# RWKV feature units inside the input projection, modulation columns inside the recurrence

## What was changed

The stage `rwkv_features` is gone. Its work becomes the class `RwkvFeatures`, woven into the feat block of the projection by `Aside`; its modulation columns become the class `Modulation`, woven into the latent recurrence as a second neighbour beside `Lru`.

- The tiles of the projection are taken in the order `TILE_ORDER`: the 15 RWKV tiles first (the three `lora` tiles, then r, k, v of each column tile), the others after. Weight tiles are loaded and split in halves of 8 row tiles; loops are written out. The output buffer is single.
- From tile 16 on each tile has 12 turns; PE takes one after every 12 matmuls. Features are made in 24 units x: 6 slices s of 192 tokens, in each the 4 column tiles j. A unit has 14 pieces, so 24 x 14 + 1 pieces meet 28 x 12 turns: one piece per turn.
- All `up` weights are loaded at once; o is double by direction; the w and a products of both directions are issued one behind the other.
- `Lru` has one PSUM bank, which makes room for `md_acc`.

```diff
+class RwkvFeatures:
+    SL = 192
+    NS = T // SL
+    PER = 14
+    PIECES = PER * NS * NJ_A + 1
...
+    def sync(self, sp):
+        for dst, name in ((self.mu, "rw_mu"), (self.par, "rw_par"), (self.bd, "bd_ones"), (self.up, "rw_up")):
+            sp.dma_start(dst[:], d[name]).then_inc(self.par_in, 16)
...
+                if v == 3:
+                    sp.wait_ge(self.mix_s.sem, self.mix_s.at("b2", x))
+                    if j + 1 < NJ:
+                        load_rkv(s, j + 1)
...
+                if v == 11:
+                    store(0, s, j, x)
+                if v == 13:
+                    store(1, s, j, x)
...
+    def tensor(self, pe):
+        pe.wait_ge(self.par_in, 64)
+        for s, j, x in self.units():
+            mm = lambda b, n, lhs, rhs: pe.matmul(self.bank[b][:, n * SL:(n + 1) * SL], lhs, rhs, start=True, stop=True)
+            for v in range(self.PER):
+                if v == 3:
+                    pe.wait_ge(self.lora_act, 2 * (s + 1))
...
+                    for r in range(2):
+                        last = mm(r, 0, self.up[half[r], 0, cols], self.lora[half[r], 0])
+                    self.pe_s.done(last, "w")
+                    for r in range(2):
+                        last = mm(r, 1, self.up[half[r], 1, cols], self.lora[half[r], 1])
+                    self.pe_s.done(last, "a")
+                if v == 6:
+                    pe.wait_ge(self.act_s.sem, self.act_s.at("sq", x))
+                    self.pe_s.done(mm(0, 0, self.bd[:], self.t1[:]), "ss")
+                    self.pe_s.done(mm(1, 0, self.up[:, 2, cols], self.lora[:, 2]), "g")
+                if v == 10:
+                    pe.wait_ge(self.dve_s.sem, self.dve_s.at("bsum", x))
+                    pe.wait_ge(self.act_s.sem, self.act_s.at("root", x))
+                    self.pe_s.done(mm(0, 0, self.bd[:], self.t1[:]), "bonus")
+                yield
...
+    def scalar(self, act):
+                if v == 4:
+                    act.wait_ge(self.pe_s.sem, self.pe_s.at("a", x))
...
+                    for r in range(2):
+                        done(act.activation(self.sg[:, r], part(r, 0), ACT.Sigmoid, bias=col(r)), f"sg{r}")
...
+                    done(act.activation(self.t1[:], self.kk[:], ACT.Square), "sq")
+                if v == 7:
+                    act.wait_ge(self.pe_s.sem, self.pe_s.at("ss", x))
+                    done(act.activation(self.t1[:], part(0, 0), ACT.Sqrt), "root")
...
+                if v == 8:
+                    powers(0)
+                if v == 11:
+                    powers(1)
...
+    def vector(self, dve):
+                if v == 8:
+                    act_at("root")
+                    done(dve.tensor_scalar(t1[:], t1[:], 1e-12, None, ALU.max), "floor")
+                    at("floor")
+                    done(dve.reciprocal(t1[:], t1[:]), "rec")
+                    at("rec")
+                    done(dve.tensor_tensor(kk[:], kk[:], t1[:], ALU.mult), "kkn")
+                if v == 9:
+                    at("kkn")
+                    dve.wait_ge(self.pool_s.sem, self.pool_s.at("weighed", x))
+                    done(dve.tensor_scalar(t1[:], sm[:, 0:SL], col(6), None, ALU.mult), "bsum")
...
+HALF = KT // 2
+TILE_ORDER = [F_WD, F_AD, F_GD] + [n + j for j in range(D_A // P) for n in (F_R, F_K, F_V)] + list(range(F_XB, FT))
+RWKV_TILES = F_XB
...
+            SLOTS = 12
+            first = RWKV_TILES + 1
+
+            def aside(program):
+                return Aside(program, other.PIECES, (FT - first) * SLOTS)
...
+            @block.tensor
+            def _(pe):
+                side = aside(other.tensor(pe))
+                for n in range(FT):
+                    for part in range(2):
+                        pe.wait_ge(low, 2 * n + part + 1)
...
+                        for g in range(NSEG):
...
+                                if t % 4 == 3 and n >= first:
+                                    side.turn()
...
+class Modulation:
+    WIDE, RING, GROUPS = QUAD * MW, 5, 4
+    PIECES = 1 + GROUPS * KT + 1
...
+    def tensor(self, pe):
+        pe.wait_ge(self.cond_silu, 1)
+        yield
+        for u in range(self.GROUPS * KT):
...
+            pe.wait_ge(self.slab_in[u % self.RING], 16 * (u // self.RING + 1))
+            for g in range(QUAD):
+                last = pe.matmul(self.acc[32 * g:32 * g + 32, :], self.sil[:, k, :], self.slab[:, u % self.RING, g * MW:(g + 1) * MW],
+                                 start=k == 0, stop=k == KT - 1, tile_position=(0, 32 * g))
+            last.then_inc(self.used, 1)
+            yield
...
-                    if w >= 2:
-                        pe.wait_ge(self.gated, w - 1)
-                    pe.matmul(self.bank[w % 2][:, 0:SEG], self.gates[:, (0, 2, 1, 3)[n], :], self.xc[:, j % 2, q * SEG:(q + 1) * SEG],
+                    if w:
+                        pe.wait_ge(self.gated, w)
+                    pe.matmul(self.bank[:, 0:SEG], self.gates[:, (0, 2, 1, 3)[n], :], self.xc[:, j % 2, q * SEG:(q + 1) * SEG],
...
-        run("rs", TC // RC, TS // RC, Lru)
+        run("rs", TC // RC, TS // RC, (Lru, Modulation))
...
-STAGES = (modulation, projection, rwkv_features, rwkv_recurrence, rwkv_output, ssd, output_projection, moe, final_norm)
+STAGES = (modulation, projection, rwkv_recurrence, rwkv_output, ssd, output_projection, moe, final_norm)
```

More of the change, by code:

```diff
@@ L313, in _ @@
             @block.sync
             def _(sp):
[L315 to L322, removed]
+                side = aside(other.sync(sp))
+                sp.wait_ge(low, 1)
+                raw_load(sp, 2)
+                for n in range(FT):
+                    for part in range(2):
+                        u = 2 * n + part
+                        if u + 3 < 2 * FT:
+                            sp.wait_ge(low, u + 2)
+                            raw_load(sp, u + 3)
+                        for _ in range(SLOTS // 2):
+                            if n >= first:
+                                side.turn()
@@ L324, in _ @@
+                side.finish()
             @block.scalar
             def _(act):
[L326 to L355, removed]
+                side = aside(other.scalar(act))
@@ L357, in _ @@
+                split(0)
+                for n in range(FT):
+                    for slot in range(SLOTS):
+                        if slot % 6 == 0:
+                            split(2 * n + slot // 6 + 1)
+                        if slot == 2 and n:
+                            store(n - 1)
+                        if n >= first:
+                            side.turn()
+                side.finish()
+                store(FT - 1)
+                act.wait_ge(out_done, 16 * FT)
             @block.vector
@@ new lines, in _ @@
+                split(0)
+                for n in range(FT):
+                    for slot in range(SLOTS):
+                        if slot % 6 == 0:
+                            split(2 * n + slot // 6 + 1)
+                        if n >= first:
+                            side.turn()
+                side.finish()
+            @block.gpsimd
+            def _(pool):
+                side = aside(other.gpsimd(pool))
+                for n in range(first, FT):
+                    for slot in range(SLOTS):
+                        side.turn()
+                side.finish()
@@ L453, in __init__ @@
         self.fin, self.finT = s.sb("fin", [P, 2, NJ]), s.sb("finT", [2 * NJ, P])
-        self.bank = [s.ps(f"bank{i}") for i in range(2)]
+        self.bank = s.ps("bank")
         self.par_in, self.pads, self.sp_done = s.sem("par_in"), s.sem("pads"), s.sem("sp_done")
```

790 lines of the change are left out of this document (414 added, 376 removed).

## The computation

```python
mod = silu(cond) @ w_mod + b_mod                       # 6 x 2048 columns, two conditions
h   = x * (1 + sc1) + sh1                              # 128 context and 1024 latent tokens, 2048 wide
f_a, xb, gb, z, xbc, dt_f, dt_b = split(h @ w_in)      # 5528 columns, the first 1920 are RWKV's
# RWKV features, elementwise over tokens but for the shift
f = u + mu * (0.5 * (u[t-1] + u[t+1]) - u)
r, k, v, wd_f, wd_b, ad_f, ad_b, gd = split(f)
g  = sigmoid(gd) @ g_up
kk = normalised per head (k * k_k)
for d in (forward, backward):
    w = exp(-0.606531 * sigmoid(w0[d] + tanh(wd) @ w_up[d]))
    a = sigmoid(a0[d] + ad @ a_up[d])
    kd = k * (1 + (a - 1) * k_a)
    y, s_fin = wkv7_scan(r, w, kd, v, kk, a, s0[d])    # the recurrence
    bonus += sum(r * kd * r_k)
```

## The kernel as it stood

| | us |
|---|---|
| median of 3 runs (5320.96 to 5327.24) | 5324.62 |
| the profiled execution | 5324.72 |
| its span on the core | 5323.0 |
| projection, feat block: first matmul to the next stage | 214.60 to 1316.94 |
| features stage | 1316.94 to 1694.66 |
| recurrence, context part with its loads | 1694.66 to 1793.29 |
| recurrence, latent part | 1793.29 to 2410 |

### Its profile

One profiled execution on the slowest core, in us unless ns is written; L12 is line 12 of the kernel. 1 busy time (PEld: TensorE's weight loads), 2 busy tenths in 40 slices (PEclk: granted clock), 3 DMA queues, 4 the chain that ended last, 5 costly groups with the idle time before them and its releaser, 6 DMA issues. The chain is left out here.

```text
span 5323.0 us, 87271 instructions
## 1 busy us (share of the span) xinstructions
PE 4268.0 (80%) x38736; PEld 3342.1 (63%) x38736; DVE 2439.8 (46%) x2312; ACT 1553.5 (29%) x1654; POOL 514.2 (10%) x298
## 2 busy tenths in 40 slices
PE   4599999998444789992265699974999999999990
PEld 1599999998112688881154344463777777777760
DVE  2410010010664355454665232327666666666667
ACT  0111111110221254450222100012555555555540
POOL 0200000000132111111010000000010100101003
PEclk7799999999666899996556899976999999999995
DMA  8522222221776222223521631144888888988876
GB/s 317 186 73 62 62 73 63 62 73 41 283 285 230 62 56 73 56 48 110 158 80 36 225 112 67 70 150 159 290 299 295 295 298 294 304 291 297 295 240 244
DMA packets 560198, 893.45 MB, mean 168 GB/s; under 512 B 147123, under 2 KB 323663, under 8 KB 533375
## 3 DMA queue, kind: packets, MB, share of 16 engines
q1 hardware_dynamic: 517708, 794.76, 43.9%
q10 hardware_dynamic: 32964, 56.31, 2.8%
q0 software_dynamic: 9216, 37.75, 2.8%
HBM read 745.15 MB, written 143.58 MB: 167 GB/s over the span
## 5 line engine op out<-in xcount | busy, mean ns | idle before, releaser
L2615 DVE TENSOR_TENSOR ex_lo<-moe_raw,ex_hi 128x2048 fp32r<-128x2048 f32 x384 | 879.7, 2291 | 417.0 <-ACT ex_hi L2551 416.8
L2551 ACT ACTIVATE ex_hi<-moe_raw 128x2048 fp32r<-128x2048 f32 x384 | 735.4, 1915 | 578.3 <-PE ex_bank L2493 351.6
L379 PE MATMUL feat_acc<-proj_hH,feat_wH 128*128 128x384 f32 x2112 | 706.5, 335 | 12.6 <-DVE feat_wL L362 12.6
L379 PE MATMUL feat_acc<-proj_hL,feat_wH 128*128 128x384 f32 x2112 | 706.3, 334 | 0.0
L379 PE MATMUL feat_acc<-proj_hH,feat_wL 128*128 128x384 f32 x2112 | 706.2, 334 | 0.0
L362 DVE TENSOR_TENSOR feat_wL<-proj_raw,feat_wH 128x2048 fp32r<-128x2048 f32 (+1 forms) x44 | 99.0, 2253 | 962.1 <-ACT feat_wH L334 962.1
L2090 PE MATMUL op_acc<-op_w,op_yT 128*128 128x512 f32 x1152 | 496.5, 594 | 25.3 <-DMA op_w<-in_w_out 25.3
L2090 PEld LDWEIGHTS op_acc<-op_w,op_yT 128*128 128x128 f32 x1152 | 219.5, 191 | 301.8 <-issue 301.8
L379 PEld LDWEIGHTS feat_acc<-proj_hH,feat_wH 128*128 128x128 f32 x2112 | 397.1, 188 | 13.0 <-DVE feat_wL L362 13.0
L379 PEld LDWEIGHTS feat_acc<-proj_hL,feat_wH 128*128 128x128 f32 x2112 | 397.1, 188 | 0.0
L379 PEld LDWEIGHTS feat_acc<-proj_hH,feat_wL 128*128 128x128 f32 x2112 | 397.0, 188 | 0.0
(11 more groups left out here) (417 smaller groups left out, 6083.7 us busy)
## 6 DMA issues: line engine op xcount, KB each, us to landing
moe_raw<-in_w_gate SPq DMA_DIRECT2D x256, 512.0 KB, 8.2
moe_raw<-in_w_up SPq DMA_DIRECT2D x256, 512.0 KB, 9.9
moe_raw<-in_w_down SPq DMA_DIRECT2D x256, 512.0 KB, 7.4
rf_wq<-in_w_mod SPq DMA_DIRECT2D x64, 1024.0 KB, 9.9
proj_raw<-in_w_in SPq DMA_DIRECT2D x43, 1024.0 KB, 5.5
mod_slab<-in_w_mod SPq DMA_DIRECT2D x8, 4096.0 KB, 30.9
scratch_FEAT<-feat_out ACTq DMA_DIRECT2D x43, 576.0 KB, 2.8
rr_feat<-scratch_RW SPq DMA_DIRECT2D x144, 128.0 KB, 3.0
```

The costliest lines, as they stand in the source:

```text
L379: last = pe.matmul(acc[k][:, g, 0:SEG], a[:, k, t, :], b[:, t, cols], start=t == 0 and j == 0, stop=t == KT - 1 and j == 2)
L2551: act.activation(hi[:, n % NS], raw[:, n % NRAW], ACT.Copy).then_inc(hi_made, 1)
L2615: dve.tensor_tensor(lo[:, n % NS], raw[:, n % NRAW], hi[:, n % NS], ALU.subtract).then_inc(lo_made, 1)
```

## Forecast, written ahead of the run

PE was taken to bound projection and latent recurrence and idle in the features stage between; from 5324.7 us, -377.7 removed, +61 projection and +71 recurrence gave -246: 5079 us, range 5025 to 5195.

## Measured

Run time went down by 4.5%.

The change took 5086.07 us (median of four runs, 5082.58 to 5089.27) where the kernel before took 5323.38 beside it: a ratio of 0.9553, 95% interval 0.9537 to 0.957, faster by 237 us. The prediction was 5079 us, within 5025 to 5195. The profiled execution has a span of 5080.8 us, 242.2 less than before.

A forecast was written before the change was run, and what follows sets the result against it.

The forecast's parts named there:

- The stage removed and where its work went: Features stage removed, -377.7 us; its work added to projection, +61, and latent recurrence, +71; together -246.
- Products and switching in the projection, +41 and +7: Projection: feature matmuls on PE +41 us if row-half pairs overlap, 58 if not; going in and out of insertions +7.
- First tile in halves, -2: Projection start: ACT's copy and DVE's subtraction ahead of the first matmul carry half the elements, -2 us.
- The start, +10: Projection, tile 16: PE's first piece waits for four parameter loads, then runs at lower clock; +10 us once, bounds 0 and 20.
- Waits later on, +5: Projection: ACT and DVE chains fit the windows between pieces 3, 6 and 10; +5 us, bounds 0 and 60.
- Rivals 2 and 4: Projection: 2, windows missed, 5209 us, chance 0.17 including nearer misses; 4, waits lower PE's clock, 5362 us, chance 0.05.
- Units in the recurrence, +58: Latent recurrence: 64 modulation units of 4 matmuls, some 10 us hidden in PE's waits; +58 us, bounds 28 and 79.
- Rival 1: Latent recurrence: units fall into PE's waits and are free, +30 instead of +71 us, 5038 us; chance 0.12.
- Silu, row sums, stores, +13: Latent recurrence: table load for Silu and back 2.6 us, sums into `md_row` 4, row stores at the end 6; +13.
- DMA, nothing: Projection and latent recurrence: moved loads stay under the rate the features stage showed, so they cost no time.
- rival 3: Latent recurrence: slabs reach PE late behind other loads in SP's queue, 2.5 us per unit, 5239 us; chance 0.07.
- +71: Latent recurrence: sum of all terms added to that stage, +71 us.

The follow-up runs named there:

- the two placed kernels: Changed kernel with modulation units ahead of the X products, 5073.82 us; that plus early lora load, later first slabs and earlier row stores, 5060.59 us.

## Review

### Why the prediction was right, step by step

- **The stage removed and where its work went**: -242.2 measured in the profile against -246. The reading that PE is the bound on both sides and idle for more than half of the stage in between (busy for 164.31 of 377.72 us) was the core of it. That the sum is only 4 us off is partly luck, as the terms below show.
- **Products and switching in the projection, +41 and +7**: 49 us by the pieces above. The choice of 41 over 58 was right, and the halves taken apart show it: 1.0 us more for each unit. The switching was sized right in sum (7 us) and spread wrongly: piece 3, which changes the tile shape, costs 0.36 us over its 0.69, pieces 6 and 10, which keep it, nothing over their 0.69 and 0.34.
- **First tile in halves, -2**: from DVE's last step on `h` to the first matmul it is 5.2 us instead of 7.4. The other 3.6 us ahead of the first matmul lie in unchanged code, and the first matmul moves by 4 us between profiles.
- **The start, +10**: 8.05 us of wait and 20 matmuls at 0.32 instead of 0.173, 2.9 us: 11. What I had not seen is that a second wait stood behind it.
- **Waits later on, +5**: none. The windows were judged too tight: in the unit above the square ends 4.1 us after the start of piece 3, as sized (4.0 to 5.0), but 7.2 were there, since the sum of 6.2 had left out the piece's own time; `bsum` ends 3.3 us after piece 6, where I had 5.0 to 7.1. The kernel with turns after every ninth matmul shows the same. Rivals 2 and 4 were farther off than I made them.
- **Units in the recurrence, +58**: 0.80 us each, 51 us. Rival 1 was wrong: pieces that come by count hide little. Put ahead of the products that wait, they cost less: the two placed kernels are 9.7 and 23.5 us shorter there, though not mainly by shorter waits.
- **Silu, row sums, stores, +13**: about 5, what is left of 7.8 when four units are taken off; the single `lru` bank, put at nothing, is in it.
- **DMA, nothing**: this step failed. I compared the mean of bytes per second with what the features stage had moved and stopped there. The mean was no limit, 151 GB/s where 279 had been seen. But the slabs and the mixer's transfers come in bursts that fill the DMA engines (0.96 at 394 GB/s above), and 22.0 us come and go with their loads: PE's own program comes by DMA too, and was late at 15 borders. That rival 3 spoke of slabs that come late to PE was the wrong half: PE never waited on `md_slab`. This term, left out, and the smaller ones, sized too high, nearly cancel: +77.9 against +71, which is luck.

### What to carry to other kernels

Work of a stage that leaves PE idle can be given to PE-bound neighbours at little more than its own PE time, if each piece's chain on the other engines fits between two pieces; count that chain from rows of the right size, and expect the first unit to wait for whatever is loaded latest, then for the next latest. Pieces ahead of the products that wait were cheaper here than pieces spread evenly. When bulk loads move beside a stage with many short matmuls, look for stops of PE that end with "issue" in the middle of a product, and try loads of half the length, one behind the other.

### What I had not expected of the hardware

- Two products on the other row half cost nothing: 0.92 us for four instructions and for eight, and the order of the eight makes no difference (0.92 and 0.93).
- PE stops in the middle of a product, on a grid of 126 matmuls, when 1 MB loads run beside it: 15 times, up to 3.3 us; not at all (0.4 us) without the loads, and 2.4 us at the longest with loads of half the length. Each of the 15 ends 1.2 to 1.5 us after a piece of the program has landed. The trace doesn't show which packet a late piece stood behind, so the queueing is inferred from this and the three runs.
